# Encoder block on eight cores: order of loads, weight splits, modulation sums and slot release

### What is the reference?

```python
mod = (silu(c) @ w_ada + b_ada)                       # six vectors of 1024
shift1, scale1, gate1, shift2, scale2, gate2 = split(mod, 6)
h = rms_norm(x, mix_pre_g) * (1 + scale1) + shift1
z = h @ w_in                                          # q 512, k 128, v 128, f 512, g_a 1024, g_f 1024
q, k = rope(rms_norm(q, q_norm_g)), rope(rms_norm(k, k_norm_g))
y_attn = attention(q, k, v) @ w_attn_branch           # 8 query heads, 2 key/value heads, of 64
y_four = real(fft2(f over positions, 128 channels)) @ w_fourier_branch
y = (sigmoid(g_a) * y_attn + sigmoid(g_f) * y_four) @ w_out
x = x + gate1 * rms_norm(y, mix_post_g)
h = rms_norm(x, ffn_pre_g) * (1 + scale2) + shift2
a, b = split(conv3(h @ w_up), 2)                      # depthwise over positions, 2 x 2816
x = x + gate2 * rms_norm((gelu(a) * b) @ w_down, ffn_post_g)
```

### What does the change do?

- SyncE issues the w_ada blocks of the shift among the first input tiles, instead of after the core's own tokens; the own tokens and the rotary tables come later, the table for keys in two halves.
- The bias row from the shift is made after tile 7 of the keys and values (8 before). The norm of the own tokens, which stood ahead of the key/value loop of ScalarE and VectorE, stands inside it (pairs 2 to 5).
- All splits of the Fourier weights stand ahead of the query chain; one gate weight split on ScalarE stands in each of its steps.
- The branches run in three pairs of banks (two before). Of the three modulation sums between the branches, one stays and two move between the two statistics of the norms. 14 filler matmuls stand ahead of the up projection.
- The first four up blocks are interleaved over the first half of their depth alone, and then finished one after the other.

```diff
-OWN_STAT_AFTER, SHIFT_AFTER, BIAS_AFTER, TURNS_FROM = 4, 7, 8, 11
+SHIFT_AFTER, BIAS_AFTER, OWN_STAT_AFTER, TURNS_FROM, OWN_FROM = 6, 7, 9, 11, 3
+LAUNCH_FILL, WARM = 40, 14
+B_PAIRS = 3
...
 def sync(sp):
-        for t in range(XT - 2):
+        xt_load(0)
+        xt_load(1)
+        for t in range(2, XT - 2):
+            ada_load(KD + t - 2)
             xt_load(t)
-        sp.dma_start(xo[:], io["x_own"]).then_inc(s_xo, 16)
-        for n in range(KD, KD + 4):
+        for n in range(KD + XT - 4, KD + XT - 2):
             ada_load(n)
...
+        for i in range(2):
+            tiles = slice(i * NT // 2, (i + 1) * NT // 2)
+            sp.dma_start(rope_k[:, tiles], io["rope_k"][:, tiles]).then_inc(s_rk[i], 16)
+            if i == 0:
+                xt_load(XT + 1)
+        sp.dma_start(xo[:], io["x_own"]).then_inc(s_xo, 16)
...
 def scalar(act):
         act.wait_ge(s_mod, 2)
         act.activation(g_hi[:, :, KP - 1::KP], shift, ACT.Copy).then_inc(s_ghi, 1)
-        act.wait_ge(s_xn, 1)
-        for k in range(KD):
-            if k == KD // 2:
-                act.wait_ge(s_bias, 1)
-                act.activation(b_row[:], ps[:, 7, 0:2 * P], ACT.Copy).then_inc(s_brow, 1)
-            act.activation(h_f[:, k, :], ...)
+        act.wait_ge(s_bias, 1)
+        act.activation(b_row[:], ps[:, 7, 0:2 * P], ACT.Copy).then_inc(s_brow, 1)
+        act.wait_ge(s_xo, 16)
+        act.activation(own_sq[:], xo[:], ACT.Square).then_inc(s_osq, 1)
...
+            if b == OWN_FROM - 1:
+                act.wait_ge(s_ostat, 1)
+                act.activation(t_std[:], own_stat, ACT.Sqrt, ...).then_inc(s_ostd, 1)
             if b:
                 k_high(b - 1)
-            if b == 1:
+            if b == OWN_FROM + 1:
+                act.wait_ge(s_xn, 1)
+                for k in range(KD):
+                    act.activation(h_f[:, k, :], ...)
                 act.wait_ge(s_hf, KD)
                 act.activation(h_hi[:], h_f[:], ACT.Copy).then_inc(s_hhi, 1)
...
+        high.upto(W_F + NG)
         for t in range(len(QT)):
             q_take(t)
...
         for t in range(len(QT)):
-            high.upto(W_F + t + 2)
+            high.upto(W_G + t + 1)
             q_std(t)
             q_high(t)
...
 def vector(dve):
+            if b == OWN_FROM:
+                dve.wait_ge(s_ostd, 1)
+                dve.reciprocal(t_rstd[:], t_std[:]).then_inc(s_orstd, 1)
+                dve.tensor_tensor(h_f[:], xo[:], t_rstd[:]..., ALU.mult).then_inc(s_xn, 1)
-            if b == 2:
+            if b == OWN_FROM + 2:
                 dve.tensor_tensor(h_lo[:], h_f[:], h_hi[:], ALU.subtract).then_inc(s_hlo, 1)
...
+        low.upto(W_F + NG)
+        dve.wait_ge(s_gtab, 3)
         for t in range(len(QT)):
             q_sums(t)
-            low.upto(W_F + t + 2)
             q_rotate(t)
             q_low(t)
-        low.upto(W_F + NG)
+        low.upto(W_G + 1)
...
 def tensor(pe):
-        for o in range(2):
+        for o in range(B_PAIRS):
             fourier_branch(o)
-        for o in range(2):
+        for o in range(B_PAIRS):
             attention_branch(o, range(3))
-        pe.wait_ge(s_rec, NH - 1)
-        for i in (2, 3, 4):
-            ada_sums(i)
-        for o in range(2):
+        for o in range(B_PAIRS):
             attention_branch(o, range(3, 4))
+        ada_sums(2)
...
+        pe.wait_ge(s_mod, 3)
+        ada_sums(3)
+        ada_sums(4)
         pe.wait_ge(s_std2, 1)
...
         lo_done(pe, W_UP + U_FIRST - 1)
-        for k in range(KD):
-            pe.wait_ge(s_hlo, 1 + k + 1)
+        filler(WARM, 7)
+        for k in range(KD // 2):
             for i in range(U_FIRST):
-                ...
+                up(i, range(k, k + 1))
+        for i in range(U_FIRST):
+            up(i, range(KD // 2, KD))
```

More of the change, by code:

```diff
@@ L58 @@
 MID_FIRST = 3
-LAUNCH_FILL = 40
+LAUNCH_FILL, WARM = 40, 14
 PAIRS = NT // 2
@@ L167, in program @@
     w_scratch = at("sq_scratch", A_S + 8 * KB, [P, D])
-    own_sq = at("own_sq", A_S, [P, KD, T])
+    own_sq = at("own_sq", 4 * KB, [P, KD, T])
     kv_t = [at(f"kv_t{i}", A_S + i * 2048, [P, 2, 2 * P]) for i in range(3)]
@@ L216, in program @@
     s_wkv, s_out = sem("wkv_loaded"), sem("out_stored")
+    s_rk, s_rq = [sem(f"rope_k_loaded{i}") for i in range(2)], sem("rope_q_loaded")
     s_xt = [sem(f"xt_loaded{i}") for i in range(XT)]
@@ L251, in program @@
     row_of = lambda i: min(i * ROWS, GROUP - ROWS)
-    ada_cols = lambda i: ps[:, (7, 6, 4, 5, 6, 7)[i], 320 + KD * i:320 + KD * (i + 1)]
+    ada_cols = lambda i: ps[:, (7, 7, 7, 7, 0, 7)[i], 320 + KD * i:320 + KD * (i + 1)]
     acc_of = lambda h: ps[:, 6 + h % 2, 0:T]
@@ L351, in sync @@
             ada_load(n)
-        for t in range(XT - 2):
+        xt_load(0)
+        xt_load(1)
+        for t in range(2, XT - 2):
+            ada_load(KD + t - 2)
             xt_load(t)
-        sp.dma_start(xo[:], io["x_own"]).then_inc(s_xo, 16)
-        for n in range(KD, KD + 4):
+        for n in range(KD + XT - 4, KD + XT - 2):
             ada_load(n)
         xt_load(XT - 2)
-        for name, dst in (("rope_k", rope_k), ("rope_q", rope_q)):
-            sp.dma_start(dst[:], io[name]).then_inc(s_cst2, 16)
-        sp.dma_start(qk_g[:], io["qk_g"].broadcast_to([P, 2 * HD]).rearrange("p (a d) -> p a d", a=2)).then_inc(s_cst2, 16)
[L361 to L365, removed]
-            xt_load(t)
-            if t - XT < SLOTS:
-                w_load(t - XT)
-            if t == XT:
+        ada_load(KD + XT - 2)
+        xt_load(XT - 1)
+        for n in range(KD + XT - 1, 2 * KD):
+            ada_load(n)
+        xt_load(XT)
+        sp.dma_start(qk_g[:], io["qk_g"].broadcast_to([P, 2 * HD]).rearrange("p (a d) -> p a d", a=2)).then_inc(s_cst2, 16)
+        for i in range(2):
[4 more added lines that the diff above has]
+        sp.dma_start(xo[:], io["x_own"]).then_inc(s_xo, 16)
+        for t in range(XT + 2, NT):
+            xt_load(t)
+            if t == XT + 2:
+                sp.dma_start(ident[:], io["ident_d"]).then_inc(s_cst3, 16)
+                sp.dma_start(rope_q[:], io["rope_q"]).then_inc(s_rq, 16)
+            if t - XT - 2 < SLOTS:
+                w_load(t - XT - 2)
+            if t == XT + 3:
                 sp.dma_start(chan[:], io["chan"]).then_inc(s_cst3, 16)
@@ L395, in gpsimd @@
         low = Weights(pool, "pool")
+        pool.wait_ge(s_cst2, 16)
+        for i in range(2):
+            half = rope_k[:, i * NT // 2:(i + 1) * NT // 2].rearrange("p t a d -> p (t a) d")
+            pool.wait_ge(s_rk[i], 16)
+            pool.tensor_tensor(half, half, qk_g[:, 1:2, :].broadcast_to([P, NT, HD]), ALU.mult).then_inc(s_gtab, 1)
         pool.wait_ge(s_osq, 1)
@@ L401, in gpsimd @@
             pool.tensor_tensor(own_sq[:, 0:w, :], own_sq[:, 0:w, :], own_sq[:, w:2 * w, :], ALU.add).then_inc(s_osum, 1)
-        pool.wait_ge(s_cst2, 16 * 3)
-        pool.tensor_tensor(rope_k[:].rearrange("p t a d -> p (t a) d"), rope_k[:].rearrange("p t a d -> p (t a) d"),
-                           qk_g[:, 1:2, :].broadcast_to([P, 2 * NT, HD]), ALU.mult).then_inc(s_gtab, 1)
+        pool.wait_ge(s_rq, 16)
         pool.tensor_tensor(rope_q[:].rearrange("p t a d -> p (t a) d"), rope_q[:].rearrange("p t a d -> p (t a) d"),
@@ L458, in scalar @@
             g_high(k)
[L459 to L462, removed]
         act.wait_ge(s_mod, 2)
@@ L465, in scalar @@
         act.activation(g_hi[:, :, KP - 1::KP], shift, ACT.Copy).then_inc(s_ghi, 1)
-        act.wait_ge(s_xn, 1)
-        for k in range(KD):
-            if k == KD // 2:
-                act.wait_ge(s_bias, 1)
-                act.activation(b_row[:], ps[:, 7, 0:2 * P], ACT.Copy).then_inc(s_brow, 1)
-            act.activation(h_f[:, k, :], h_f[:, k, :], ACT.Identity, scale=gain[:, 0, k:k + 1], bias=mod[:, SHIFT1, k:k + 1])\
-                .then_inc(s_hf, 1)
+        act.wait_ge(s_bias, 1)
+        act.activation(b_row[:], ps[:, 7, 0:2 * P], ACT.Copy).then_inc(s_brow, 1)
+        act.wait_ge(s_xo, 16)
+        act.activation(own_sq[:], xo[:], ACT.Square).then_inc(s_osq, 1)
         def k_squares(b):
@@ L508, in scalar @@
             act.activation(v_at(b), v_of(b), ACT.Copy).then_inc(s_v, 1)
+            if b == OWN_FROM - 1:
+                act.wait_ge(s_ostat, 1)
+                act.activation(t_std[:], own_stat, ACT.Sqrt, scale=1.0 / D, bias=eps[:]).then_inc(s_ostd, 1)
             if b:
                 k_high(b - 1)
-            if b == 1:
+            if b == OWN_FROM + 1:
+                act.wait_ge(s_xn, 1)
+                for k in range(KD):
+                    act.activation(h_f[:, k, :], h_f[:, k, :], ACT.Identity, scale=gain[:, 0, k:k + 1], bias=mod[:, SHIFT1, k:k + 1])\
+                        .then_inc(s_hf, 1)
                 act.wait_ge(s_hf, KD)
@@ L564, in scalar @@
                 q_squares(t + 1)
-        high.upto(W_F + NG)
         def yf_high(g):
@@ L751, in vector @@
                                      ALU.mult, ALU.subtract).then_inc(s_glo, 1)
```

(66 more changed lines are left out.)

### What does the profiler show before the change?

How to read it: one execution, slowest core, us unless ns; L and a number is a source line. 1 busy time by engine, 2 the same in 40 slices (tenths; PEclk the granted TensorE clock), 3 DMA queues, 4 the chain that set the end, 5 groups by cost and what they waited for, 6 DMA issues and landing times.

```text
span 655.7 us, 9772 instructions; the slowest of 8 cores (642.4 to 655.7 us)
## 1 busy us (share of the span) xinstructions
PE 595.0 (91%) x4004; PEld 555.6 (85%) x4004; DVE 396.0 (60%) x554; ACT 303.8 (46%) x559; POOL 59.6 (9%) x32
## 2 busy tenths in 40 slices
PE   7888999999659999899999999938899999999993
PEld 6878888877649888789999998928899999999992
DVE  1584443674562788837653275094799999863324
ACT  4673104553445333464444035453666666664420
POOL 0000420020013242111000023100000000000000
PEclk9987787888669999899999989978999999999997
DMA  8999996002222542447630054400866665544522
GB/s 240 330 313 327 313 283 240 1 0 98 95 65 97 164 158 96 145 141 193 197 97 1 1 183 150 159 22 26 289 224 232 208 241 195 183 167 167 181 75 65
DMA packets 28700, 104.32 MB, mean 159 GB/s; under 512 B 3952, under 2 KB 4848, under 8 KB 27120
## 3 DMA queue, kind: packets, MB, share of 16 engines
q1 hardware_dynamic: 28656, 103.69, 48.4%
HBM read 102.63 MB, written 1.05 MB: 158 GB/s over the span
## 4 chain that ended last, share of the span: by engine, by line
PE 74%; DVE 10%; DMA 8%; ACT 5%; issue 2%; SPq 1%; DVEq 0%; ACTq 0%
PE ps L87 15%; PE ps L88 15%; PE ps L89 14%; PE ps L1238 9%; PE ps L1074 8%; DMA x_pair<-in_x_pairs 3%; DMA ada_early<-in_w_ada 3%; PE ps L1221 2%; PE ps L1220 2%; PE ps L1179 2%; DVE w_lo L311 2%; PE ps L1024 2%; PE ps L1031 2%; ACT w_hi L308 2%; DMA w_st<-in_w_stream 1%
## 5 line engine op out<-in xcount | busy, mean ns | idle before, releaser
L87 PE MATMUL ps<-h_hi,w_hi 128*128 128x260 f32 x480 | 138.6, 289 | 14.9 <-DVE w_lo L311 10.1
L311 DVE TENSOR_TENSOR w_lo<-w_st,w_hi 128x1024 fp32r<-128x1024 f32 x90 | 111.4, 1243 | 53.7 <-ACT w_hi L308 53.5
L88 PE MATMUL ps<-h_lo,w_hi 128*128 128x260 f32 x480 | 137.3, 286 | 0.0
L89 PE MATMUL ps<-h_hi,w_lo 128*128 128x260 f32 x480 | 136.6, 285 | 0.0
L308 ACT ACTIVATE w_hi<-w_st 128x1024 fp32r<-128x1024 f32 x106 | 110.8, 1050 | 20.5 <-DMA w_st<-in_w_stream 19.6
L87 PEld LDWEIGHTS ps<-h_hi,w_hi 128*128 128x128 f32 x480 | 91.9, 191 | 18.1 <-DVE w_lo L311 11.0
L88 PEld LDWEIGHTS ps<-h_lo,w_hi 128*128 128x128 f32 x480 | 91.8, 191 | 1.6
L89 PEld LDWEIGHTS ps<-h_hi,w_lo 128*128 128x128 f32 x480 | 92.0, 192 | 0.0
L1074 PE MATMUL ps<-wkv,xt 128*128 128x256 f32 x256 | 72.2, 453 | 1.7 <-DVE g_lo L750 1.7
L1074 PEld LDWEIGHTS ps<-wkv,xt 128*128 128x128 f32 x256 | 58.8, 232 | 12.5 <-issue 1.7
L1238 PE MATMUL ps<-p_f,v 128*128 128x260 f32 x256 | 67.4, 387 | 1.7 <-ACT p_f L613 1.7
(11 more groups left out here) (187 smaller groups left out, 1052.7 us busy)
## 6 DMA issues: line engine op xcount, KB each, us to landing
w_st<-in_w_stream SPq DMA_DIRECT2D x106, 512.0 KB, 4.4
ada_mid<-in_w_ada SPq DMA_DIRECT2D x24, 512.0 KB, 6.3
x_pair<-in_x_pairs SPq DMA_DIRECT2D x8, 1024.0 KB, 22.9
ada_early<-in_w_ada SPq DMA_DIRECT2D x16, 512.0 KB, 20.2
xt<-in_x_t SPq DMA_DIRECT2D x16, 512.0 KB, 16.2
ada_late<-in_w_ada SPq DMA_DIRECT2D x8, 512.0 KB, 7.1
pos<-in_pos SPq DMA_DIRECT2D x1, 1056.0 KB, 8.9
x_own<-in_x_own SPq DMA_DIRECT2D x1, 1040.0 KB, 23.8
```

The costliest lines, as they stand in the source:

```text
L87: pe.matmul(out, w_hi, x_hi, start=first, stop=False)
L88: pe.matmul(out, w_hi, x_lo, start=False, stop=False)
L89: return pe.matmul(out, w_lo, x_hi, start=False, stop=last)
L311: self.engine.tensor_tensor(w_lo[u][:], w_st[u][:], w_hi[u][:], ALU.subtract)\
```

### How long did it take before?

| | before |
|---|---|
| time, median of 3 | 661.17 us |
| profiled execution | 657.67 us |
| its span on the slowest core (all: 642.4 to 655.7) | 655.7 us |
| TensorE busy | 595.0 us, 91% |
| VectorE busy | 396.0 us, 60% |
| ScalarE busy | 303.8 us, 46% |
| GpSimd busy | 59.6 us, 9% |
| granted TensorE clock, cores 0 and 1 | 0.916 |
| granted TensorE clock, cores 2 to 7 | 0.949 to 0.958 |
| DMA | 104.32 MB, 159 GB/s |

### What happened to the run time?

Run time went down by 2.7%.

| | before | changed |
|---|---|---|
| time, median of all executions, this comparison | 660.66 us (657.77 to 663.49, 4) | 649.04 us (643.24 to 663.33, 4) |
| compared executions of the changed kernel | | 643.24 and 643.90 us |
| ratio of the compared executions | | 0.9727 (0.9667 to 0.9788) |
| profiled execution, span of its slowest core | 657.67, 655.7 us | 654.18, 652.5 us |
| TensorE, VectorE, ScalarE, GpSimd busy | 595.0, 396.0, 303.8, 59.6 us | 592.2, 394.3, 303.1, 58.5 us |

A forecast was written before the change was run, and what follows sets the result against it. TensorE, 91% busy, was taken as the bound. Query stage 9 us, modulation sums 5 and up projection 4 sum to 18 us, less 2 us in the key/value loop: 645 us, range 637 to 655 us.

The forecast's parts named there:

- may cost 2 us: Key/value loop of VectorE and ScalarE: own-token normalization now inside it, links already just in time; may cost 2 us.
- its way to a slower kernel: Normalization delays turned keys and h_lo, TensorE waits some 10 us before query projection, lower clock follows: 666 us; slower, 0.04.
- Gate 0 9 us sooner: Query stage: with Fourier weight splits ahead of the query chain, gate 0 starts at about 185 us, not 193.8: 9 us.
- three splits thought to leave the query chain: Query stage: the ScalarE/VectorE chain ahead of gate 0 loses three Fourier weight splits, part of the 9 us.
- The 3.25 us behind the chain: Query stage: 3.25 us of splits follow the ScalarE/VectorE query chain; some of it goes, part of the 9 us.
- The sums are worth 5 us: Branches: about two thirds of 6.23 us of modulation sums move into the norm, where TensorE idles; 5 us with clock.
- 4 us for work that moves and 1 us for the clock: Modulation sums: 4 us from moving them into TensorE's idle time in the norm, 1 us as the clock drops less.
- The up projection is worth 4 us: Up projection: filler keeps the clock up, 1 us; slots freed in steps take 3 of 4.2 us of w_lo waits.

### Why the time was right and two steps of the sum were not

The forecast was 645 us, with 18 us won in three places (9 in the query stage, 5 by the modulation sums, 4 in the up projection) and 2 us lost in the key/value loop. The compared executions took 643.2 and 643.9 us. That the time came out right was luck: the sum held only in part, and a clock that it did not speak of made up the difference.

**What the change is worth.** On cores whose mean granted clock was 0.94 or more the kernel before took 646.0 us and the changed one 638.3, a gain of 7.7 us; on cores near 0.917 it was 656.1 and 649.5, a gain of 6.6 (8.5 and 8.4 on the two chips where both ran side by side). So 7 to 8 us are the program's. With the key/value part put back as before (order of loads, own-token normalization ahead of the loop, bias row a tile later) the other three parts gained 15.0 and 13.9 us. So the key/value part gives back about 7 us: 7.3 at either clock over all executions, and on one chip near 0.917 6.2 us by putting it back and 6.5 us when it was the only change.

None of 36 executions of the kernel before was free of a pair below 0.94; three of 19 of the changed kernel were, and those took 643.2, 643.9 and 644.0 us. The comparison rests on the first two. Some 7 to 8 us of the 17.6 are the program's and about 10 us are the clock of the slowest pair. On two other chips the changed kernel's median was 653.2 and 669.7 us, where the kernel before had 673.4 and 674.0. The changed kernel has fewer lowered pairs on the same chip, so it may have a part in that; what part of it does so stays open. With the up slots and filler as the only change one execution of ten was free of such a pair too (646.7 us).

**The step that failed: "may cost 2 us".** The forecast said that the own-token normalization, moved inside the key/value loop, may cost 2 us because the loop's links already came just in time. Its mechanism was right and its size was not: the whole key/value part cost about 7 us. The loop is a chain in which ScalarE and VectorE wait for each other pair by pair. 9.65 us of normalization went into it one step after another, behind the first key transpose, which TensorE makes behind tile 11 in both kernels. The timelines of TensorE on core 2, before and changed, show that transpose and the start of the query projection:

```profile
115.66 0.60 PE L1062 MATMUL ps<-ident,k_t 128*128 128x128 f32 x4
...
136.30 0.48 PE L87 MATMUL ps<-w_hi,h_hi 128*88 128x512 f32 x1
```

```profile
114.55 0.63 PE L1080 MATMUL ps<-ident,k_t 128*128 128x128 f32 x4 [1.03 <-issue]
...
144.80 0.73 PE L88 MATMUL ps<-w_hi,h_hi 128*88 128x512 f32 x1 [1.12 <-DVE h_lo L838]
```

These are 20.6 and 30.3 us. The stretch is the same whatever else was changed, and at either clock: 20.6 to 20.8 us on all 48 profiled cores with the old order, 30.2 to 30.7 on all 40 with the new one. The query projection behind it then ran 2 us longer (17.5 us before, 18.9 to 20.2 now at the high clock), since it began at half clock behind the stop and had a mean of 0.89 where it had had 1.00.

The new order also won something, but less than it cost. The row that the shift adds to keys and values, which the loop waits for at its start, was ready 8 us sooner on core 2; the first transpose came only 3.4 us sooner (median of the profiled cores at 0.94 or more, 116.3 and 112.9 us), in part because the loop first met a GpSimd memset that had slid behind the own-token sums, a wait of 7.5 us. With the memset moved ahead the transpose came at 110.1 us and the kernel gained 1.9 us at the high clock, nothing at the lower one; the 30.2 us behind it stayed. Together 9.6 and 2.0 us later and 3.4 us sooner make 8.2 us (an estimate from these medians), close to the 7 us measured.

The forecast knew this wait: its way to a slower kernel had TensorE wait some 10 us before the query projection, and 666 us in the end. The 10 us came; the slower kernel did not, as the other three parts gained 14 to 15.

**"Gate 0 9 us sooner" was mis-sized: from the end of the query projection to gate 0 it measured 4.0 to 4.5 us,** and 4 to 5 us for the whole kernel when the splits were the only change. Of the three splits thought to leave the query chain, only two were in it: its first step took 5.6 us before and 5.7 after. The 3.25 us behind the chain were one split of 1.23 us, stretched while GpSimd made its own split. That stretch did not go away, it moved into the chain: on core 1 the product of the second query tile took 2.50 us where its like takes 0.69, while GpSimd ran from 181.70 to 184.06. The timelines of VectorE and GpSimd there:

```profile
182.11 2.50 DVE L732 TENSOR_TENSOR q_z<-q_z,h_rs 86x512 f32<-86x512 f32 x1
```

```profile
181.70 2.36 POOL L313 TENSOR_TENSOR w_lo<-w_st,w_hi 128x1024 fp32r<-128x1024 f32 x1 [38.02 <-ACT w_hi L310]
```

The Trainium skill says of this, in "SBUF — State Buffer", section "Who interferes with whom", that a VectorE operation of two SBUF inputs contends with the reads of GpSimd for a shared port that is locked and not divided. The trace agrees: the product ended 0.55 us after GpSimd did, about one normal duration (0.69 us) behind it.

**"The sums are worth 5 us" held in size, but not in its parts.** The branches fell by 6.2 us on core 2, and the two sums moved into the norm cost nothing there (46.0 us before, 45.6 after). As the only change, sums and bank pairs gave 8.0 us at the high clock and 5.6 near 0.917. The forecast had 4 us for work that moves and 1 us for the clock. TensorE's busy time in the branches fell by 8.2 us (33.63 to 25.43). A sum takes 1.84 us at full clock, so the two that moved are 3.7 us of it, and some 4.5 us are clock (an estimate from these rows): behind the sums the old kernel ran at half clock, and the changed one stayed at full clock. This is core 2 of the kernel before, TensorE alone:

```profile
365.00:371.50 6.50, 6.13 (x28) 0.50 0.43 161
```

Against it came a new wait for a low half, 2.4 us on this core. So the clock's share was taken some 3 us too small, and the new wait hid it.

**"The up projection is worth 4 us" held:** 132.2 to 127.9 us, and 5.6 us at the high clock and 5.2 near 0.917 (4.4 on its own chip) as the only change. The three waits for low halves in it are gone in the changed kernel. How much is filler and how much the slots was not run apart.

The parts nearly add: near 0.917, on one chip, the three gave 13.5 us one by one (4.3, 4.8 and 4.4) and 14.4 together; at the high clock 18.5 and 15.0 over all executions. The forecast's 18 us for them was high by 3 to 4, its 2 us for the fourth low by about 5; at equal clock the two misses point the same way, and the clock of the slowest pair made up for both.

### What carries over to other kernels?

Before moving work into a loop in which two engines hand each pair back and forth, add its full duration to that chain, unless the loop has idle time on both sides at once; an earlier start is worth only as much as it brings forward the point that the loop has to meet later (here a transpose in TensorE's own order: 8 us became 3.4). Take the share of a long row apart before counting it as work: 3.25 us was 1.23 us of work and 2 us of another engine's. With eight cores and the time of the slowest, compare cores at equal granted clock as well as times; a 7 us gain and a 17 us gain can be the same program.

### What did the runs show of the hardware?

The granted clock took a third value besides full and half speed. In the profiled executions every pair near 0.917 had one stretch of 144 to 163 us in which its clock was 0.81 (or half, behind stops) and never full, and both pairs at 0.87 (in the kernel with the key/value part alone) had two. Most began 28 to 132 us from the start of the span and one at 197 us, so no single stage of the kernel brings it. Here are 120 to 140 us of the kernel before on core 1 and on core 2:

```profile
120.00:140.00 20.00, 19.85 (x84) 16.59 (x83) 12.93 (x24) 8.98 (x30) 0.00 (x0) 0.81 0.00 0
```

```profile
120.00:140.00 20.00, 15.95 (x78) 12.49 (x77) 14.77 (x34) 11.63 (x48) 3.51 (x1) 1.00 0.00 0
```

At 0.81 a tile of keys and values took 4.20 us, at 1.00 it took 3.45. The Trainium skill tells in "TensorE: Matmul & The Clock Gate", section "Seeing it yourself", of a peak-current limiter that takes a die to 13/16 of full speed when three of its cores run dense matmuls. The traces agree with the level (13/16 is 0.8125, the rows show 0.81), and differ in the reach and in how long it holds, as each stretch ended while the matmuls went on: here pairs were lowered one by one, with cores 0 and 1 at 0.916 and cores 2 and 3 of the same die at 0.95 in one execution. The measurement decides: it is the pair that shares the clock here, though both pairs of a die were sometimes down together (means of 0.79 to 0.82 on four cores of a die in three executions of 697 to 701 us, two of the kernel with up slots and filler alone and one of the changed kernel). What chooses the pair was not found; the share of lowered pairs for the kernel before was 36 of 52, 38 of 44 and 44 of 44 on three chips.
